# Transposes of a tile's picks placed behind four dense blocks; two scatter batches on each of a quarter's last four blocks

## The edit

In the quarter behind a turn, the transposes come after the quarter's first four dense blocks, which carry no scatter batch. Then 24 blocks carry one batch each, and the last four carry two each. The turns of tiles 0 and 1, ahead of the first group, stay where they are, and quarters without a turn are as before. VectorE's and ScalarE's programs are not touched.

```diff
--- before.py
+++ after.py
@@ -1898,10 +1898,11 @@
                             mm = pe.matmul(scat[h][:, n * HK:(n + 1) * HK], oh2[:, h, n, :], oh1w[:, h, j, n // 2, :, n % 2], start=(j == 0), stop=(j == 2), skip_group_check=True)
                     mm.then_inc(sc_ps, 1)
 
-                def quarter(i4, scattering):
+                def quarter(i4, scattering, tile=None):
                     g, q4 = divmod(i4, 4)
-
-                    def block_steps(i, clear):
+                    n, b0 = QB // VB, batch0(i4)
+
+                    def block_steps(i, clear, first, count):
                         for s in range(VB):
                             pe.wait_ge(v_in[s], g * (16 * NKEY // VB) + i * 16 + (q4 * (16 * QB // VB) + 16))
                             e1 = slice(s, s + 1) if clear else bass.ds(i * VB + (q4 * QB + s), 1)
@@ -1911,15 +1912,23 @@
                                 mm = pe.matmul(vacc[:, k, :], vbuf[:, s, k * P:(k + 1) * P], W[:, e1, :].rearrange("p o t -> p (o t)"),
                                                start=(clear and s == 0 and k % 2 == 0), stop=False, skip_group_check=True)
                             mm.then_inc(v_used, 1)
-                            if scattering:
-                                batch(batch0(i4) + i * VB + s, s)
-                    lo = 0
-                    if q4 == 0:
-                        block_steps(0, True)
-                        lo = 1
+                            for x in range(count):
+                                batch(first + (s * count + x), s * count + x)
+                    if tile is None:
+                        lo = 0
+                        if q4 == 0:
+                            block_steps(0, True, b0, 1 if scattering else 0)
+                            lo = 1
+                        hold(pe)
+                        with pe.Fori(lo, n) as i:
+                            block_steps(i, False, i * VB + b0, 1 if scattering else 0)
+                        return
                     hold(pe)
-                    with pe.Fori(lo, QB // VB) as i:
-                        block_steps(i, False)
+                    block_steps(0, False, b0, 0)
+                    turn(tile)
+                    with pe.Fori(1, n - 1) as i:
+                        block_steps(i, False, i * VB + (b0 - VB), 1)
+                    block_steps(n - 1, False, b0 + (n - 2) * VB, 2)
 
                 def scatter(b0):
                     with pe.Fori(0, QB // VB) as i:
@@ -1970,9 +1979,7 @@
                     quarter(4 * g, True)
                     if g:
                         sums(g - 1, 0)
-                    if not last:
-                        turn(2 * g + 2)
-                    quarter(4 * g + 1, True)
+                    quarter(4 * g + 1, True, None if last else 2 * g + 2)
                     if g:
                         sums(g - 1, 1)
                     if last:
@@ -1988,9 +1995,7 @@
                         for k in range(KC):
                             mm = pe.matmul(nps[:, 0:TS], ones[:, :], sqb[:, 0:2, :].rearrange("p a t -> p (a t)")[:, k * TS:(k + 1) * TS], start=(k == 0), stop=(k == KC - 1))
                         mm.then_inc(ns_ready, 1)
-                    else:
-                        turn(2 * g + 3)
-                    quarter(4 * g + 3, not last)
+                    quarter(4 * g + 3, not last, None if last else 2 * g + 3)
                     pe.wait_ge(v_used, g * NKEY + (NKEY + VB))
                     pe.sem_inc(vacc_ready, 1)
                 sums(NGRP - 1, 0)
```

## The program it belongs to

```python
def blk(args):
    xb, eb, gb = args
    act = jax.nn.gelu(jnp.einsum('td,tkd->tk', xb, u_tab[eb]))
    return jnp.einsum('tk,tkd->td', gb * act, v_tab[eb])
```

## The kernel as it stood

| | before |
|---|---|
| time, median of 3 | 4181.01 us (4173.49 to 4185.76) |
| the profiled execution: its time, its span | 4190.64 us, 4188.7 us |
| granted TensorE clock, mean | 0.942 |
| PE busy | 3734.3 us (89%) |
| DVE busy | 2812.8 us (67%) |
| ACT busy | 1557.3 us (37%) |
| dense blocks, L1911, PE | 8192 matmuls, 1912.0 us, idle before them 29.4 us |
| scatter batches, L1898, PE | 6144 matmuls, 287.0 us, idle before them 144.3 us |
| gathers of `u_tab` rows, L1295 | 1088 |

### One profiled run, no edit

How to read it: one execution, slowest core, us unless ns; L and a number is a source line. 1 busy time by engine, 2 the same in 40 slices (tenths; PEclk the granted TensorE clock), 3 DMA queues, 4 the chain that set the end, 5 groups by cost and what they waited for, 6 DMA issues and landing times.

```text
span 4188.7 us, 66081 instructions
## 1 busy us (share of the span) xinstructions
PE 3734.3 (89%) x21008; PEld 2938.9 (70%) x21008; DVE 2812.8 (67%) x6544; ACT 1557.3 (37%) x3675; POOL 1610.4 (38%) x1252
## 2 busy tenths in 40 slices
PE   8998879999999959963799998989889999999998
PEld 3655556666566638852678777778778888788887
DVE  3333427677877764776998898999978888784100
ACT  3222211111111111129755555555546555565300
POOL 0000003333333441442566656565657666572000
PEclk9999989999999979985899999999999999999999
DMA  7333344555566585772799999999899999996444
GB/s 230 110 109 95 95 139 136 174 186 168 166 218 217 190 295 172 264 293 82 269 356 356 369 348 362 359 348 376 333 365 384 384 382 368 383 376 241 135 153 138
DMA packets 416129, 1060.32 MB, mean 253 GB/s; under 512 B 39664, under 2 KB 171376, under 8 KB 415984
## 3 DMA queue, kind: packets, MB, share of 16 engines
q0 software_dynamic: 168000, 610.87, 39.6%
q1 hardware_dynamic: 242928, 437.39, 29.7%
q10 hardware_dynamic: 5056, 10.49, 0.7%
HBM read 1032.00 MB, written 26.62 MB: 253 GB/s over the span
## 4 chain that ended last, share of the span: by engine, by line
PE 42%; DVE 17%; issue 11%; DMA 10%; POOL 4%; ACT 2%; PEld 1%; ACTq 0%; POOLq 0%; DVEq 0%; PEldq 0%; SPq 0%
PE vacc L1911 17%; PE vacc L717 10%; DVE rows L1479 8%; DMA rows<-in_peer_u,eidx 8%; PE scat L1849 4%; PE vacc L686 4%; POOL rows L1295 3%; PE vacc L1824 2%; DMA vbuf<-in_peer_v 2%; ACT dist L1711 1%; PE scat L1898 1%; DVE oh1w L1534 1%; DVE eidf L1377 1%; DVE oh L1530 1%; POOL hot L1287 1%
## 5 line engine op out<-in xcount | busy, mean ns | idle before, releaser
L1911 PE MATMUL vacc<-W,vbuf 128*128 (+1 forms) x8192 | 1912.0, 388 | 29.4 <-DMA vbuf<-in_peer_v 21.6
L1295 POOL DMA_INDIRECT rows<-in_peer_u,eidx x1088 | 1348.7, 1240 | 1071.9 <-DVE dots L1479 672.8
L1911 PEld LDWEIGHTS vacc<-W,vbuf 128*128 128x128 f32 x8192 | 1545.8, 193 | 229.9 <-issue 29.1
L1479 DVE CUSTOM_DVE_ANT_0 rows<-rows,htok 128x1024 f32<-128x1024 f32 x1088 | 1332.6, 1247 | 202.6 <-DMA rows<-in_peer_u,eidx 194.7
L1711 ACT ACTIVATE dist<-iota,e2s 128x128 bf16<-128x128 f32 x2048 | 649.1, 390 | 44.6 <-DVE wpart L1514 42.8
L1287 POOL TENSOR_TENSOR hot<-hot,cid 128x864 f32<-128x864 f32 x68 | 146.9, 2164 | 1038.6 <-DVE hot L1467 1038.1
L1718 ACT ACTIVATE W<-scat 128x256 f32 (+1 forms) x512 | 195.5, 382 | 838.0 <-PE scat L1898 834.1
L717 PE MATMUL vacc<-W 128*128 128x384 f32 x1280 | 441.3, 500 | 22.2 <-ACTq L625 19.9
L1898 PEld LDWEIGHTS scat<-oh1w,oh 128*128 128x128 bf16 x6144 | 262.4, 101 | 227.0 <-ACT oh L1714 102.0
L1898 PE MATMUL scat<-oh1w,oh 128*128 128x64 bf16 x6144 | 287.0, 198 | 144.3 <-ACT oh L1714 88.5
L717 PEld LDWEIGHTS vacc<-W 128*128 128x128 f32 x1280 | 243.7, 194 | 194.8 <-issue 22.9
(11 more groups left out here) (292 smaller groups left out, 2810.4 us busy)
## 6 DMA issues: line engine op xcount, KB each, us to landing
vbuf<-in_peer_v SPq DMA_DIRECT2D x512, 512.0 KB, 6.6
W<-in_w_in SPq DMA_DIRECT2D x80, 512.0 KB, 4.6
W<-in_wq SPq DMA_DIRECT2D x64, 512.0 KB, 5.2
vbuf<-in_w_ada SPq DMA_DIRECT2D x9, 2048.0 KB, 8.1
rows<-in_peer_u,eidx POOLq DMA_INDIRECT x1088
W<-in_w_in SPq DMA_DIRECT2D x16, 1024.0 KB, 5.7
W<-in_w_out SPq DMA_DIRECT2D x2, 4096.0 KB, 13.5
W<-in_w_ada SPq DMA_DIRECT2D x3, 2048.0 KB, 15.9
```

The source lines that it names most:

```text
L1295: g.indirect_dma_start(rows[:, s, :], None, table[:, :], bass.IndirectOffsetOnAxis(ap=eidx[:, (t // 2) % 2, t % 2, col:col + 1], axis=0)). ...
L1479: v.tensor_tensor_reduce(rows[:, s, :], rows[:, s, :], htok[:, t % 2, :], 1.0, 0.0, ALU.mult, ALU.add, dots[t % 3][:, c:c + 1]).then_inc(u ...
L1911: mm = pe.matmul(vacc[:, k, :], vbuf[:, s, k * P:(k + 1) * P], W[:, e1, :].rearrange("p o t -> p (o t)"), start=(clear and s == 0 and k % ...
```

## Expected

The prediction took TensorE, VectorE and the DMA engines as nearly matched. 50 us added less 43 us given back made it 7 us slower: 4188 us, 8 times in 10 between 4164 and 4212 us.

## Measured

The edit cost 0.64% of the run time.

| | before | after |
|---|---|---|
| time, median of 8 runs each | 4179.91 us (4169.89 to 4192.33) | 4207.61 us (4202.78 to 4218.33) |
| ratio, 95% interval | | 1.0064 (1.0047 to 1.0082) |
| span of the profiled execution | 4188.7 us | 4200.8 us |
| granted TensorE clock, mean | 0.942 | 0.944 |

The change costs 27.7 us, 0.64%. The two profiled spans differ by only 12.1 us, because the execution after happened to reach the first moved turn 18.7 us sooner (the last batch of quarter 0 ended at 2140.2 us, before at 2158.9 us), in code that the change doesn't touch. From that batch to the last dense block it took 2036.9 us (to 4177.1), before 2008.1 us (to 4167.0): 28.8 us more, which agrees with the medians. All that follows is read in this stretch.

A forecast was written before the change was run, and what follows sets the result against it.

The forecast's parts named there:

- What bounds the kernel there: Where the change acts, TensorE (3.9 us a step), VectorE (3.1 us a batch or more) and DMA engines are nearly matched.
- What is removed: TensorE's wait for the picks at the six moved turns goes: 34.6 us, 5.8 us each.
- What is added: At six moved turns VectorE and the gathers stand still 8.3 us longer, until the later transposes: 50 us.
- The 9.0 us from the transposes to the first ready batch: At a moved turn, this time stays 9.0 us, and TensorE has only one dense block for it.
- What is given back: A moved quarter's last eight batches on four blocks take 24 us, not 31.2: 7.2 us returned, six times 43 us.
- The way to the other side: Quarter ends run at TensorE's 17 to 20 us; each turn returns 12 us or more: 4155 us. Faster by over 0.3%: 0.18.

The follow-up runs named there:

- the early turn: Kernel before, transposes ahead of the quarter's blocks: 4118.48 us with each dot product halved, 4086.93 us with every second table block also cut to 16 rows.
- the late turn: Changed kernel, transposes behind four blocks: 4144.05 us with each dot product halved, 4127.54 us with every second table block also cut to 16 rows.

## Afterwards

### Why it came out slower, as forecast, and by four times as much

**The main cause.** In the six quarters with a moved turn the first scatter batch (the twelve matmuls that fill a part of `W` from VectorE's one-hot tiles) comes later: this lead-in, from the old quarter's last batch, is 119.8 us in sum in place of 78.3 us, because five dense blocks now stand ahead of it. What supplies the batches makes good only part of that, as VectorE has room for two one-hot tiles only and its gathered rows don't come faster. It stands still 43.5 us more until the transposes are back, and its other waits for TensorE shrank by only 20.9 us, while its waits for gathered rows didn't shrink. The stretch from the first moved turn to the last dense block took 28.8 us longer, which are the measured 27.7 us. Where the lead-in was changed the time followed. With the transposes behind one or two blocks the first batch was hardly later (75.2 and 81.0 us) and the time was that of before, 4181.07 and 4180.73 us against 4182.66 us. With the order of the change but the transposes first it was 151.3 us and the loss 50.8 us. With five dot products squeezed in ahead of the transposes' use it was 141.7 us and the loss 41.9 us.

**What bounds the kernel there: right.** The forecast had TensorE, VectorE and the DMA engines nearly matched. An undisturbed quarter ran with PE busy 126.26 of 126.30 us and the DMA engines at a share of 1.00 and 398 GB/s. With dot products halved VectorE's waits for gathered rows rose from 119.6 to 281.6 us and those for TensorE at the one-hot tiles from 54.4 to 130.7 us: both stand close behind VectorE. The Trainium skill, page "Trainium Kernel Development and Optimization", section "Key Constraints", says that DMAs issued from different queues all run on the same 16 engines. The trace agrees: in that quarter (3410 to 3537 us) the queue of the gathers from GpSimd holds 65.9% of the 16 engines' time and the queue of the table's stream from SyncE 34.3%, which together is that share of 1.00.

**What is removed: right, and worthless.** The forecast had TensorE's wait for the picks gone at the six moved turns. Its 34.6 us vanished. It then waited 47.6 us more for one-hot tiles and 8.7 us more for `vacc`. With the transposes behind two blocks the 34.6 us shrank to 2.2 us, and nothing was gained.

**What is added: right, a little large.** Forecast was a standstill 8.3 us longer at each turn, 50 us in sum. It was 43.5 us, and the first batch came 41.5 us later. The 9.0 us from the transposes to the first ready batch hold only for the two turns at which VectorE also normalises a group (8.8 us after); at the others the first batch came 3.8 to 4.9 us behind the transposes.

**What is given back: the term that was too large.** The forecast had the quarter's last eight batches, crowded onto four blocks, take 24 us in place of 31.2 us, which returns 43 us over six turns. They did return 38.3 us (202.8 to 164.5 us, or 27.4 us a quarter), though unevenly: 29.5 to 31.2 us a quarter where top-k work is mixed in, 22.4 to 26.8 us in the last three. But the quarters' 32 batches together returned 29.8 us. One part is that waits for the table's blocks, 11.2 us in the last eight before, fell among the earlier batches after.

**What the sum left out.** It closed its books at the quarter's end. VectorE leaves a crowded end with no batch ready, and the debt is carried on: the five quarters in between took 13.5 us longer and the stretch behind the last one 3.7 us. Of these 17.2 us 8.7 us are the groups' ends, where TensorE waits for VectorE to empty `vacc` (5.7 to 14.4 us). Such a debt behind the quarter doesn't cost by itself: with the transposes behind two blocks the five quarters in between took 18.1 us longer as well, and the time was that of before, as the 32 batches had returned 19.7 us against a lead-in only 2.7 us longer. TensorE's clock is the other thing left out: a block behind such a wait took 5.99 us in place of 3.70 us, and over the whole stretch, all terms together, TensorE was busy 7.6 us longer with the same instructions (1898.6 to 1906.2 us), about a quarter of the loss. With the parts put right the sum gives 41.5 - 29.8 + 17.2 = 28.9 us, where the forecast said 7. The measured time lies in the stated range of 4164 to 4212 us, but partly by luck: the added term, 8.5 us too large, hid a part of the 13 us that were not given back and the 17 us that were left out. Slower by over 0.3% had been given a chance of 0.36, less than the 0.46 for a time within 0.3%. The Trainium skill, page "TensorE: Matmul & The Clock Gate", section "The HAM clock gate", says that the throttled state is the default, that activity releases it, and names two states, 1.2 and 2.4 GHz. The trace agrees: behind the 3.34 us wait at a group's end the granted clock was 0.50 (1.2 GHz) for 4.4 us and then 1.00 (2.4 GHz). The block at that place took 5.99 us in place of 3.70 us, and the mean granted clock of the last eight batches of one quarter was 0.93 where it had been 1.00 for the 90 us ahead of them.

**The way to the other side** named ahead was that the last eight batches would run at TensorE's own pace, 17 to 20 us a quarter. On average they never did, not even with dot products halved and nearly half of the table left out (22.6 us).

**What stays open.** The change's 27.7 us aren't divided between VectorE's work and the gathers. Kernels that leave out half of each dot product, or nearly half of the table as well, can't do it, as this also shrank the wait at the early turn (34.6 to 8.2 us with both) while the 119.8 us behind the five blocks stayed; there the late turn lost 25.6 us with halved dot products and 40.6 us with both. Spreading the double batches over the quarter left 18.7 us of loss, against the change's 27.7 us, with intervals that overlap, so the share of the crowded end is about a third by the medians and isn't shown to be more than nothing. Nor did a run hold TensorE's clock fixed, so what its 7.6 us add apart from the waits is not shown.

### What to carry to other kernels

Ahead of moving a handover so that the consumer no longer waits, ask how far ahead the producer may run. Where two buffers are all it has, hardly any work can be banked: most of a gap in the consumer's demand is lost to the producer (here 27.7 of 41.5 us), and asking for two units a step later only calls for a rate that it may not have. Move a handover by as much as the producer is late (here one or two blocks) and no more; and if both are near their limit expect nothing even then, and carry the sum past the quarter that is edited, to the next place where the consumer needs the producer.

### What was not expected of the hardware

- Halving VectorE's dot product (from 1.22 to 0.69 us each, 1024 to 512 elements) took 64 us off the whole kernel (4182.66 to 4118.48 us). In the stretch from the first moved turn on VectorE was busy 348 us less (1464.6 to 1116.8 us), but the stretch was only 35 us shorter (2008.1 to 1973.1 us); waits for gathered rows took up 162 us and those for TensorE at the one-hot tiles 76 us.
- Dot products taken in the gap were not free: at the turn shown five of them took 12.0 us, more than the 10.2 us for which VectorE stood still there, although up to six gathered rows can be held. 5.8 of the 12.0 us were waits for rows, so the gathers had nothing in store. The first batch came 21.9 us later over six turns.
